# Two-layer pair of transformer blocks on one core: order and buffers of the head pairs in the three attentions

**Profile.** One profiled execution on the slowest core, in us unless ns is written; L12 is line 12 of the kernel. 1 busy time (PEld: TensorE's weight loads), 2 busy tenths in 40 slices (PEclk: granted clock), 3 DMA queues, 4 the chain that ended last, 5 costly groups with the idle time before them and its releaser, 6 DMA issues.

```text
span 1978.7 us, 32211 instructions
## 1 busy us (share of the span) xinstructions
PE 1862.4 (94%) x10670; PEld 1603.6 (81%) x10670; DVE 1638.0 (83%) x2193; ACT 1141.5 (58%) x1616; POOL 36.1 (2%) x47
## 2 busy tenths in 40 slices
PE   3999998988999999999999999988799998889998
PEld 2989998866788888888888888866689997679997
DVE  7999995768999999999999989887887758887554
ACT  3445444454777777777777777754654435545443
POOL 2000000000000000000000000000000000000000
PEclk9999999999999999999999999988999999999999
DMA  9978995557799999999999999958478874845772
GB/s 326 352 250 308 384 365 154 172 177 244 261 343 359 344 361 341 359 341 360 341 361 341 360 341 359 339 191 244 142 234 279 283 262 148 245 159 189 224 222 80
DMA packets 368485, 551.26 MB, mean 279 GB/s; under 512 B 35827, under 2 KB 293110, under 8 KB 368342
## 3 DMA queue, kind: packets, MB, share of 16 engines
q1 hardware_dynamic: 365392, 547.81, 82.3%
q10 hardware_dynamic: 2118, 1.46, 0.3%
q0 software_dynamic: 832, 0.30, 0.1%
HBM read 548.38 MB, written 1.08 MB: 278 GB/s over the span
## 4 chain that ended last, share of the span: by engine, by line
PE 84%; DVE 9%; ACT 3%; issue 2%; DMA 1%; POOL 0%; DVEq 0%; ACTq 0%; POOLq 0%
PE ps L445 25%; PE ps L447 25%; PE ps L446 25%; ACT prob L1410 2%; PE ps L960 2%; PE ps L1193 2%; DVE units_low L440 1%; DVE mod_acc L1733 1%; PE ps L1068 1%; PE ps L945 1%; DVE x_tokens L1760 1%; PE ps L796 1%; DVE x_normed L1759 1%; PE ps L771 1%; PE ps L933 1%
## 5 line engine op out<-in xcount | busy, mean ns | idle before, releaser
L440 DVE TENSOR_TENSOR units_low<-raw_units,units_high 128x1024 fp32r<-128x1024 f32 (+1 forms) x838 | 982.7, 1218 | 144.9 <-ACT units_high L436 142.1
L436 ACT ACTIVATE units_high<-raw_units 128x1024 fp32r<-128x1024 f32 (+1 forms) x838 | 846.3, 1057 | 300.0 <-PE ps L447 267.8
L445 PE MATMUL ps<-units_high,hT_high 128*128 128x512 f32 (+1 forms) x1040 | 412.1, 396 | 1.6 <-DVE hT_low L2161 1.4
L447 PE MATMUL ps<-units_high,hT_low 128*128 128x512 f32 (+1 forms) x1040 | 408.8, 393 | 0.0
L446 PE MATMUL ps<-units_low,hT_high 128*128 128x512 f32 (+1 forms) x1040 | 405.9, 390 | 0.0
L445 PE MATMUL ps<-hT_high,units_high 128*128 128x256 f32 x1248 | 346.3, 277 | 6.5 <-DVE hT_low L1802 5.2
L446 PE MATMUL ps<-hT_low,units_high 128*128 128x256 f32 x1248 | 345.5, 277 | 0.0
L447 PE MATMUL ps<-hT_high,units_low 128*128 128x256 f32 x1248 | 345.5, 277 | 0.0
L445 PE MATMUL ps<-units_high,aT_high 128*128 128x512 f32 x632 | 255.1, 404 | 1.2 <-DVE qkT L1997 0.6
L447 PE MATMUL ps<-units_high,aT_low 128*128 128x512 f32 x632 | 248.7, 393 | 0.0
L446 PE MATMUL ps<-units_low,aT_high 128*128 128x512 f32 x632 | 247.1, 391 | 0.0
(11 more groups left out here) (283 smaller groups left out, 1430.2 us busy)
## 6 DMA issues: line engine op xcount, KB each, us to landing
raw_units<-in_moe_w_gate SPq DMA_DIRECT2D x352, 256.0 KB, 4.5
raw_units<-in_moe_w_up SPq DMA_DIRECT2D x352, 256.0 KB, 5.8
raw_units<-in_moe_w_down SPq DMA_DIRECT2D x176, 512.0 KB, 6.3
mod_in<-in_mod_w SPq DMA_DIRECT2D x96, 512.0 KB, 6.8
mod_in<-in_w_mod SPq DMA_DIRECT2D x96, 512.0 KB, 5.4
raw_units<-in_w_gu SPq DMA_DIRECT2D x176, 256.0 KB, 3.8
raw_units<-in_w_down SPq DMA_DIRECT2D x44, 512.0 KB, 4.2
raw_units<-in_w_in SPq DMA_DIRECT2D x32, 512.0 KB, 6.8
```

The costliest lines, as they stand in the source:

```text
L436: eng.activation(whi[:rows, high_slot(f, n), 0:width], raw[:rows, raw_slot(f, n), 0:width], ACT.Copy).then_inc(f.hi, 1)
L440: eng.tensor_tensor(low[:rows, raw_slot(f, n), 0:width], raw[:rows, raw_slot(f, n), 0:width], whi[:rows, high_slot(f, n), 0:width].bitcast ...
L445: pe.matmul(dst, ah, bh, start=start, stop=False, **kw)
L447: return pe.matmul(dst, al, bh, start=False, stop=stop, **kw)
```

**Old kernel.**

| what | us |
|---|---|
| median of 3 runs (lowest to highest) | 1982.32 (1982.13 to 1983.02) |
| span of the profiled execution | 1978.7 |
| PE busy in it | 1862.4 (94%) |
| DVE busy | 1638.0 (83%) |
| ACT busy | 1141.5 (58%) |
| first attention, about | 416 to 450 |
| second attention, about | 1369 to 1416 |
| third attention, about | 1700 to 1750 |

**Task.**

```python
s = einsum("qd,kd->qk", q, k) * scale + bias_or_mask
p = softmax(s)                 # over the keys
o = einsum("qk,kd->qd", p, v)
```

**Modification.**

`prob` gets four places instead of two: pairs alternate between the old two and two more, laid over `aT_low`, which is idle in an attention. VectorE waits for the transposes of the head four back instead of two back. ScalarE copies the transposes of pair p-1 in step p, behind the exponentials of pair p, instead of those of pair p; its loop has one step more, and `ending()` stands in that last step. TensorE's value products of pair p-2 stand at the front of step p, ahead of the wait for maxima and the scores, instead of at its end.

```diff
--- before.py
+++ after.py
@@ -217,6 +217,9 @@
     gu_silu = sb("gu_silu", [P, T, FW])
     act = sb("act", [P, T, FW])
     aTh = sb("aT_high", [P, 2, FK, S], F32R)
+    scores_room = ExitStack()
+    prob_more = scores_room.enter_context(nc.sbuf_tensor("prob_in_aT_low", [P, 2, T, S], F32))
+    scores_room.close()
     aTl = sb("aT_low", [P, 2, FK, S], F32R)
     silu_c = sb("silu_c", [P, 16])
     freq = sb("frequencies", [P, C_W - C_HERE])
@@ -251,6 +254,11 @@
     prob_both = mx("prob", [P, 4 * T * S])
     prob = prob_both[:, 0:2 * T * S].rearrange("p (i t s) -> p i t s", i=2, t=T)
     more_bias = qkv[:, 2 * QKV2 + 4 * P:2 * QKV2 + 4 * P + 2 * T * S].rearrange("p (i t s) -> p i t s", i=2, t=T)
+
+    def prob_at(i):
+
+        return (prob if i % 4 < 2 else prob_more)[:, i % 2, :, :]
+
     probT = prob_both[:, 2 * T * S:4 * T * S].rearrange("p (i a b) -> p i a b", i=2, a=4)
     gate_acc2 = qkT[:, 12:16, :].rearrange("p a b -> p (a b)")
     cols_acc3 = prob_both
@@ -924,6 +932,22 @@
             pairs = (n + 1) // 2
             pair = lambda p: range(2 * p, min(2 * p + 2, n)) if 0 <= p < pairs else ()
             for p in range(pairs + 2):
+                for j in pair(p - 2):
+                    pe.wait_ge(s_pte, i0 + j + 1)
+                    if second and j == n - 2:
+                        pe.wait_ge(s_ho, 6 * (a - 1) + 2)
+                    h = order[j]
+                    v = heads[h][4]
+                    left, right = beside_later(order, j)
+                    for qt in range(T):
+                        dst = ps[:, 2 * qt + h // 8, (h % 8 - left) * HD:(h % 8 + 1 + right) * HD]
+                        nk = key_tiles(second, qt)
+                        for kt in range(nk):
+                            at = kt * width + v
+                            last = pe.matmul(dst, probT[:, j % 2, qt * key_tiles(second, 0) + kt, :],
+                                             qkv[:, at - left * HD:at + (1 + right) * HD],
+                                             start=kt == 0, stop=kt == nk - 1)
+                    last.then_inc(s_pv, 1)
                 if p and p < pairs:
                     pe.wait_ge(s_max, i0 + 2 * p)
                 for qt in range(T):
@@ -943,24 +967,8 @@
                         for kt in range(key_tiles(second, qt)):
                             at = (qt * key_tiles(second, 0) + kt) * P
                             last = pe.transpose(ps[:, 6 + j % 2, at:at + P],
-                                                prob[:, j % 2, qt, kt * P:(kt + 1) * P], ident)
+                                                prob_at(j)[:, qt, kt * P:(kt + 1) * P], ident)
                     last.then_inc(s_ptp, 1)
-                for j in pair(p - 2):
-                    pe.wait_ge(s_pte, i0 + j + 1)
-                    if second and j == n - 2:
-                        pe.wait_ge(s_ho, 6 * (a - 1) + 2)
-                    h = order[j]
-                    v = heads[h][4]
-                    left, right = beside_later(order, j)
-                    for qt in range(T):
-                        dst = ps[:, 2 * qt + h // 8, (h % 8 - left) * HD:(h % 8 + 1 + right) * HD]
-                        nk = key_tiles(second, qt)
-                        for kt in range(nk):
-                            at = kt * width + v
-                            last = pe.matmul(dst, probT[:, j % 2, qt * key_tiles(second, 0) + kt, :],
-                                             qkv[:, at - left * HD:at + (1 + right) * HD],
-                                             start=kt == 0, stop=kt == nk - 1)
-                    last.then_inc(s_pv, 1)
 
         def y_transposes(a, first, end):
 
@@ -1400,21 +1408,22 @@
             second = a > 0
             order = head_order(second)
             n, i0 = len(order), HEADS_BEFORE[a]
-            for p in range((n + 1) // 2):
-                pair = range(2 * p, min(2 * p + 2, n))
-                for i in pair:
+            pairs = (n + 1) // 2
+            pair = lambda p: range(2 * p, min(2 * p + 2, n)) if 0 <= p < pairs else ()
+            for p in range(pairs + 1):
+                for i in pair(p):
                     h = order[i]
                     ac.wait_ge(s_max, i0 + i + 1)
                     for qt in range(T):
                         nk = key_tiles(second, qt) * P
-                        last = ac.activation(prob[:, i % 2, qt, 0:nk], prob[:, i % 2, qt, 0:nk], ACT.Exp,
+                        last = ac.activation(prob_at(i)[:, qt, 0:nk], prob_at(i)[:, qt, 0:nk], ACT.Exp,
                                              bias=negm(qt, h), scale=-1.0, accum_out=sums(qt, h))
                     last.then_inc(s_exp, 1)
                 if p < AHEAD:
                     split_high(ac, f, n_out + p, 0, rows)
-                if p == (n - 1) // 2 and ending is not None:
+                if p == pairs and ending is not None:
                     ending()
-                for j in pair:
+                for j in pair(p - 1):
                     ac.wait_ge(s_ptp, i0 + j + 1)
                     if j >= 2:
                         ac.wait_ge(s_pv, i0 + j - 1)
@@ -1911,8 +1920,8 @@
                                 scalar=8.0, in1=masks[:, 0, :, :].rearrange("p t (a b) -> p (t a) b", b=GW),
                                 op0=ALU.mult, op1=ALU.add))
                     ve.wait_ge(s_sc_ps, i0 + i + 1)
-                    if i >= 2:
-                        ve.wait_ge(s_ptp, i0 + i - 1)
+                    if i >= 4:
+                        ve.wait_ge(s_ptp, i0 + i - 3)
                     for qt in range(T):
                         nk = key_tiles(second, qt) * P
                         if not second:
@@ -1925,7 +1934,7 @@
                             bias = act[:, qt, 0:nk]
                         least = small[:, 16 + h:17 + h] if second and 4 <= h < 10 else 3e38
                         ins = ve.tensor_tensor_reduce(
-                            out=prob[:, i % 2, qt, 0:nk], in0=ps[:, 4 + i % 2, qt * S:qt * S + nk], in1=bias,
+                            out=prob_at(i)[:, qt, 0:nk], in0=ps[:, 4 + i % 2, qt * S:qt * S + nk], in1=bias,
                             scale=-0.125, scalar=least, op0=ALU.add, op1=ALU.min, accum_out=xstat[:, 0, qt, h:h + 1])
                         if qt < T - 1:
                             ins.then_inc(dch, 1)
```

**Estimate beforehand.** The prediction took a loop of waits, no full engine, to bound the attentions. 11 to 12 us for each 16-head attention and 9 to 10 us for the first gave +33 us: 2015 us, range 2002 to 2027.

**Effect.** Slower: a run takes 3.2% more time than it did.

The changed kernel takes 2048.98 us (median of 5 runs, 2045.7 to 2057.46) against 1983.02 us before (1982.13 to 1987.78): ratio 1.0322, 95% interval 1.03 to 1.0344. It is slower by 66 us, as forecast in sign and twice the forecast 33 us in size; the time lies outside the stated range.

A forecast was written before the change was run, and what follows sets the result against it.

The forecast's parts named there:

- A loop of waits sets the pace; the change closes a longer one.: Attentions: no engine is full; pairs took 5.26 us, and now exponentials, copy, value products, scores and maxima run in series.
- 7.35 us a step with a high part, 6.4 us without.: New loop per pair: serial terms make 6.4 us; ScalarE's high part of the weight unit adds about 0.95.
- Sum +33 us.: Whole kernel: 11 to 12 us lost in each 16-head attention, 9 to 10 us in the first.
- TensorE's lower activity might cost clock, hence the wider upper side.: TensorE in the attentions: possible clock loss, given no size of its own, only a wider range up to 2027 us.
- Nothing around it can take this back.: After each attention: what follows needs the last heads, so the +33 us stays in the total.
- The first pair gives some back, the last costs about 1 us.: Ends of an attention: first pair has no copies behind it; last pair's transposes behind value products cost about 1 us.
- If the copies did not hold the scores back, about 1976 us.: Opposite case: loop loses 1.80 us of value products, VectorE holds it near 5 us a pair; faster given 0.05.
- The extra place buys nothing.: Extra place for maxima in the attentions: no gain, as the maxima now wait for scores.

**Why the prediction had the direction and missed the size.**

The main cause of the measured loss is one closed loop of waits, which needs both halves of the change. TensorE makes the value products of pair p-2 ahead of the scores of pair p. These products need copies which ScalarE now makes behind the exponentials of pair p-1. So exponentials, copies, products, scores and maxima of each pair stand in series. With the products at the end of the step and all else as changed the kernel took 1976.9 us; with the products in front and all else as before it took 1970.9 us; with both, 2049.0 us, against 1983 to 1986 us for the kernel before. The second part of the cause is TensorE's clock: in the lengthened attentions it waits up to 4.0 us in a step, and the granted clock fell to 0.73 to 0.78. With matmuls that compute nothing wanted put into those waits the changed kernel took 2021.8 us, with the loop as it was. So of the 66 us lost, as far as this run separates them, about 36 are the loop and 28 to 30 the clock.

- **"A loop of waits sets the pace; the change closes a longer one."** Right. The changed trace shows exactly this order; in the second attention (1395 to 1455 us) the value products waited for the copies 7 times, 22.0 us in total.
- **"7.35 us a step with a high part, 6.4 us without."** Nearly right at full clock. In the 16-head attentions of the changed kernel 7.52 us was measured in the one step that ran at a granted clock of 1.0 throughout, and with 5 or 3 useless matmuls in each wait most steps took 7.5 to 7.7 and 6.7 to 6.8 us. The sum was 0.15 to 0.4 us a step short: the sixteen product instructions held the scores back for 1.98 us, not 1.80. With the useless matmuls the third step of each of these attentions took 8.2 us, 0.5 us of it a wait for the second head's maxima, which the sum had put at nothing. Moving the high part out of the loop saved 18.7 us, which bears out that it was in it.
- **"Sum +33 us."** This is what the loop costs with the clock held up: with those 5 or 3 useless matmuls in each wait the 21 steps between the pairs of the three attentions took 33.8 us more than before (139.1 less 105.3), and the kernel 36 us more (2021.8 less 1985.7). The granted clock of the three attentions was 0.99, 0.94 and 0.91 there, against 1.00, 0.86 and 0.93 before. That the total fits so well is in part luck: by attention it was 10.2, 9.7 and 13.9 us, where 9 to 10 and twice 11 to 12 were forecast.
- **"TensorE's lower activity might cost clock, hence the wider upper side."** This is the step that failed. The term was left out of the sum and given 12 us in the range; it measured 28 to 30 us (166.8 less 139.1 us in the 21 steps; 66 less 36 us in the whole). The sixteen product instructions of a step took 2.05 us at a granted clock of 1.0 (2.4 GHz) and 3.78 us at 0.50 (1.2 GHz, 1411.70 to 1415.40); the eight score instructions behind them took 1.13 and 1.61 us. Both lie in the loop, and 2.2 of the 2.9 us between a step of 7.5 us and one of 10.4 are theirs. The kernel before already showed the price. The first two steps of its second attention took 6.9 us each and the later ones 5.15 us, and its scores took 2.08 us there against 1.13 us later; the second step of its third attention, at a clock of 1.0, took 5.16 us. The stretch of the kernel before (granted clock 0.58, third from the end) and the scores in it:

```profile
1370.00:1380.00 10.00, 5.66 (x24) 3.94 (x24) 7.27 (x21) 6.71 (x20) 0.00 (x0) 0.58 0.94 305
...
1378.32 2.08 PE L933 MATMUL ps<-qkT 64*128 64x256 f32 x8 [1.95 <-DVE head_stats L1927]
```

- **"Nothing around it can take this back."** Right: 61.5 us of the 64.8 us by which the two profiled executions differ lie in the 21 steps.
- **"The first pair gives some back, the last costs about 1 us."** Right. The first step shortened from 3.5 to 2.7 us in the first attention, from 6.9 to 5.6 us in the second and from 6.0 to 4.2 us in the third. The tail of the second, from the last pair's exponentials (at 1410.24 before, 1450.91 after) to the end of the products (1418.2 and 1460.3), grew by 1.4 us.
- **"If the copies did not hold the scores back, about 1976 us."** With the loop opened on either side, by the products put back or by the copies and places left as before, the kernel took 1976.9 or 1970.9 us. That is 8.6 and 14.6 us less than the kernel before took beside them (1985.5 us), where 6 us had been forecast. The first figure fits by its total only: its products stood at the end of the step again, and its steps took 3.9 to 6.7 us and not near 5.
- **"The extra place buys nothing."** Not tried by itself, so open. The kernel with only the products moved has two places and is the fastest of all, so four are not needed for that gain.

The Trainium skill, "TensorE: Matmul & The Clock Gate", section "HAM oscillation — how this bites in real kernels", says that a kernel whose matmul bursts alternate with waits goes back to the slow clock again and again. This case agrees in the main, though not in every step: granted clock 0.73 to 0.78 in the three attentions after, with a wait for ScalarE of 2.3 to 4.0 us in each step of the 16-head attentions, where the page's example waits for DMA; behind one wait of 3.47 us the clock was 1.0.

**What to carry to other kernels.**

When two engines are both given a pipeline shift, follow one item through both queues and write down what each engine does between; two shifts that each open a loop can close a new one together, and each should be timed alone. If the forecast is that TensorE will wait longer in every step, put the clock into the sum as a term of its own: reprice the matmuls that lie in the loop from rows of a slow stretch of the same kernel.

**What the runs showed of the hardware.**

Added work made the kernel faster. With five useless matmuls (10 instructions, 2.43 us) in each wait of the steps with a high part and three in the others, the granted clock was 1.0 in the second attention from 1390 to 1430 us, with PE busy for 8.0 to 9.0 of each 10 us, and the whole kernel was 27 us faster than with idle waits.

Neither the busy share of a stretch nor the length of a wait tells the clock by itself. In the changed kernel two stretches that follow each other had (window, length, busy time of PE, PEld, DVE, ACT and POOL, granted clock, DMA share, GB/s):

```profile
1410.00:1420.00 10.00, 6.34 (x32) 5.38 (x32) 4.88 (x13) 4.17 (x14) 0.00 (x0) 0.68 0.35 87
1420.00:1430.00 10.00, 5.11 (x41) 4.37 (x41) 4.87 (x11) 5.93 (x15) 0.00 (x0) 1.00 0.52 146
```

With the high part behind the copies, products that followed a wait of 2.47 us took 3.64 us (granted clock 0.53), and those of the next step, which followed a wait of 2.43 us, took 2.05 us (1.00). In the changed kernel one step ran at 1.0 (7.52 us) between two slow ones (10.44 and 9.34 us), so a single step's duration says little about the stage.
